# 32 more token columns leave the dense expert products of a PEER layer

**Profile.** The page is one execution under the profiler, slowest core; times in us unless marked ns, Lnnn a source line. Parts: engine busy times, 40 slices in busy tenths (PEclk is TensorE's granted clock), DMA queues, the critical chain, the costliest instruction groups (busy, mean ns, idle before and its releaser), DMA issues. The chain is left out here.

```text
span 3652.9 us, 58356 instructions
## 1 busy us (share of the span) xinstructions
PE 3478.7 (95%) x22668; PEld 3291.4 (90%) x22668; DVE 2002.7 (55%) x3924; ACT 1066.8 (29%) x1164; POOL 2086.9 (57%) x1667
## 2 busy tenths in 40 slices
PE   6999987889989999999999999998999999999997
PEld 6988854558989999999999999998999999999997
DVE  7831223234126897864454544443666666666665
ACT  4111132343223232333333333332222222222222
POOL 2533316004443457766666666665877777777773
PEclk9999989999999999999999999999999999999998
DMA  4598878663331236777777777777877877878773
GB/s 152 193 364 314 333 286 279 216 234 119 117 123 70 81 117 231 283 272 273 302 282 271 273 289 291 275 273 268 309 291 290 299 298 292 301 282 307 296 293 136
DMA packets 257979, 910.81 MB, mean 249 GB/s; under 512 B 98401, under 2 KB 131682, under 8 KB 179426
## 3 DMA queue, kind: packets, MB, share of 16 engines
q1 hardware_dynamic: 178386, 557.38, 42.8%
q0 software_dynamic: 36864, 268.45, 17.8%
q10 hardware_dynamic: 42576, 83.07, 6.1%
HBM read 828.34 MB, written 78.12 MB: 248 GB/s over the span
## 5 line engine op out<-in xcount | busy, mean ns | idle before, releaser
L127 POOL TENSOR_TENSOR wl<-raw,wh 128x512 fp32r<-128x512 f32 x1280 | 1758.2, 1405 | 1177.7 <-ACT wh L121 1177.2
L121 ACT ACTIVATE wh<-raw 128x2048 fp32r<-128x2048 f32 x324 | 620.7, 1916 | 2057.1 <-PE acc L1854 721.9
L1852 PE MATMUL acc<-vh,wh 128*128 128x392 f32 x2048 | 703.7, 344 | 27.5 <-DVEq L1910 14.1
L1516 PE MATMUL acc<-hh,wh 128*128 128x392 f32 x2048 | 709.8, 347 | 3.7 <-POOL wl L127 3.7
L1517 PE MATMUL acc<-hl,wh 128*128 128x392 f32 x2048 | 698.5, 341 | 0.0
L1853 PE MATMUL acc<-vl,wh 128*128 128x392 f32 x2048 | 696.5, 340 | 0.0
L1518 PE MATMUL acc<-hh,wl 128*128 128x392 f32 x2048 | 696.1, 340 | 0.0
L1854 PE MATMUL acc<-vh,wl 128*128 128x392 f32 x2048 | 695.7, 340 | 0.0
L145 PE MATMUL acc<-hh,wh 128*128 128x256 f32 (+1 forms) x1920 | 547.1, 285 | 9.5 <-DVE tt L425 6.1
L146 PE MATMUL acc<-hl,wh 128*128 128x256 f32 (+1 forms) x1920 | 544.5, 284 | 0.0
L147 PE MATMUL acc<-hh,wl 128*128 128x256 f32 (+1 forms) x1920 | 542.7, 283 | 0.0
(11 more groups left out here) (338 smaller groups left out, 3644.6 us busy)
## 6 DMA issues: line engine op xcount, KB each, us to landing
raw<-units SPq DMA_DIRECT2D x324, 1024.0 KB, 4.9
kr<-cache_k SPq DMA_DIRECT2D x128, 512.0 KB, 6.6
vr<-cache_v SPq DMA_DIRECT2D x128, 512.0 KB, 5.9
expert_acts<-ast ACTq DMA_DIRECT2D x128, 196.0 KB
expert_gates<-gs ACTq DMA_DIRECT2D x14, 1792.0 KB
a<-expert_acts SPq DMA_DIRECT2D x32, 784.0 KB
g<-expert_gates SPq DMA_DIRECT2D x32, 784.0 KB
output_steps<-qo ACTq DMA_DIRECT2D x16, 288.0 KB, 7.6
```

The source lines that it names most:

```text
L121: act.activation(m.wh[s][:, :, :], m.raw[s][:, :, :], ACT.Copy).then_inc(m.hi_done, 1)
L127: x = pool.tensor_tensor(m.wl[s][:, part, :], m.raw[s][:, part, :], m.wh[s][:, part, :].bitcast(F32), ALU.subtract)
L1516: pe.matmul(o, m.wh[s][:, k, :], m.hh[:, k, NA:T], start=(k == 0), stop=False)
L1852: pe.matmul(o, m.wh[s][:, 4 * e + d, :], vh[gg][:, e, :], start=(e == 0), stop=False)
```

**Timings so far.**

| what | value |
| --- | --- |
| median of 3 runs | 3651.08 us (3650.06 to 3653.28) |
| span of the profiled execution | 3652.9 us (one of these executions, its own record) |
| TensorE matmul busy | 3478.7 us, 95% |
| TensorE weight load busy | 3291.4 us, 90% |
| VectorE busy | 2002.7 us, 55% |
| ScalarE busy | 1066.8 us, 29% |
| GpSimd busy | 2086.9 us, 57% |
| DMA packets, bytes | 257979, 910.81 MB |
| q0 (software, the row gathers) | 36864 packets, 268.45 MB, 17.8% of 16 engines |

**Task.**

```python
def block(hb):                       # hb: 128 tokens
    q = (hb @ w_q).astype(jnp.float32).reshape(PEER_BLOCK, PEER_HEADS, 2, PEER_HALF)
    s = jnp.einsum('thcd,hckd->thck', q, keys)
    s1, i1 = lax.top_k(s[:, :, 0], PEER_TOPK)
    s2, i2 = lax.top_k(s[:, :, 1], PEER_TOPK)
    ...
    top_s, top_p = lax.top_k(cand_s, PEER_TOPK)
    idx = jnp.take_along_axis(cand_i, top_p, axis=-1)
    gate = jax.nn.softmax(top_s, axis=-1)
    u = u_tab[idx]
    act = jax.nn.gelu(jnp.einsum('thkd,td->thk', u, hb).astype(jnp.float32))
    v = v_tab[idx].astype(jnp.float32)
    return jnp.einsum('thk,thkd->td', gate * act, v).astype(h.dtype)
```

**Change tried.** Another 32 columns (NX) leave the dense products, so ND goes from 392 to 360. Their 128 rows each are gathered in quarters: four partitions hold one token's four quarters of 512 values (SEG = 4), so a gather takes 128 pieces of 2 KB. The four partial dot products are added by one matmul with a 0/1 matrix. The dense columns are in three tiles of 120 rather than four of 98; gates are made in 90 batches rather than 98, the last one 18 units before the end of stage_e; the gates of eight expert blocks are loaded at once; ScalarE makes the high part in two halves, so that GpSimd begins after the first.

```diff
 def split_hi(m, act, u, s, pair, used=None):
...
-    act.activation(m.wh[s][:, :, :], m.raw[s][:, :, :], ACT.Copy).then_inc(m.hi_done, 1)
+    for k in range(0, KT, KT // 2):
+        act.activation(m.wh[s][:, k:k + KT // 2, :], m.raw[s][:, k:k + KT // 2, :], ACT.Copy).then_inc(m.hi_done, 1)
 def split_lo(m, pool, u, s):
-    pool.wait_ge(m.hi_done, u + 1)
     for k in range(0, KT, KT // 4):
+        if k % (KT // 2) == 0:
+            pool.wait_ge(m.hi_done, u * 2 + (1 + 2 * k // KT))
         part = slice(k, k + KT // 4)
...
 NA = P
-ND = T - NA
-DT, DW = 4, ND // 4
-BW = 28
+NX = 32
+SEG = P // NX
+DX = D // SEG
+N0 = NA + NX
+ND = T - N0
+DT, DW = 3, ND // 3
+BW = 24
...
 def gathers_by(e):
-    return min(HK, max(0, (e - 8) * 11 // 10))
+    return min(HK, max(0, (e - 9) * 9 // 8))
+def gathers_x_by(e):
+    return min(HK, max(0, (e - 11) * 8 // 7))
+def dots_x_by(e):
+    return min(HK, max(0, (e - 14) * 8 // 7))
...
# stage_e, GpSimd, after the row gathers of unit e
+                for k in range(gathers_x_by(e), gathers_x_by(e + 1)):
+                    if k >= GX:
+                        pool.wait_ge(S["x_dotted"], k - GX + 1)
+                    pool.indirect_dma_start(out=ugx[k % GX][:, :], out_offset=None, in_=ins["expert_u"].rearrange("e (s n) -> (e s) n", s=SEG),
+                                            in_offset=bass.IndirectOffsetOnAxis(ap=m.idxx[:, k:k + 1], axis=0)).then_inc(ugx_in[k % GX], 16)
...
# stage_e, TensorE
-                    pe.matmul(o, m.wh[s][:, k, :], m.hh[:, k, NA:T], start=(k == 0), stop=False)
+                    pe.matmul(o, m.wh[s][:, k, :], m.hh[:, k, N0:T], start=(k == 0), stop=False)
...
+            pe.wait_ge(S["x_dotted"], HK)
+            pe.matmul(m.acc[:, 0, 1, 0:HK], m.xsel[:, 0:P], actx[:, :], start=True, stop=True).then_inc(S["x_summed"], 1)
...
# stage_e, VectorE
+            def dot_x(k):
+                dve.wait_ge(ugx_in[k % GX], 16 * (k // GX) + 16)
+                dve.scalar_tensor_tensor(ugx[k % GX][:, :], ugx[k % GX][:, :], 1.0, hq[:, :], ALU.mult, ALU.mult, accum_out=actx[:, k:k + 1]).then_inc(S["x_dotted"], 1)
...
# stage_f: loads of gates
+        def load_gates(sp, i):
+            sp.wait_ge(S["weighed"], i * 2 + 2)
+            sp.dma_start(m.gates[:, :, :, :].rearrange("p b e n -> p b (e n)"), m.gD[:, :, ds(i * (2 * GRP) + 2 * GRP, 2 * GRP), :].rearrange("b p e n -> p b (e n)")).then_inc(m.gates_in, 16)
...
# stage_f, GpSimd, after the row gathers of unit j
+                for k in range(rows_x_by(j), rows_x_by(j + 1)):
+                    if k >= GX:
+                        pool.wait_ge(S["x_added"], k - GX + 1)
+                    pool.indirect_dma_start(out=vgx[k % GX][:, :], out_offset=None, in_=ins["expert_v"].rearrange("e (s n) -> (e s) n", s=SEG),
+                                            in_offset=bass.IndirectOffsetOnAxis(ap=m.idxx[:, k:k + 1], axis=0)).then_inc(vgx_in[k % GX], 16)
...
# stage_f, VectorE
-                        x = m.xt[:, 4 * n + d, NA:T]
+                        x = m.xt[:, 4 * n + d, N0:T]
...
+            def add_row_x(k):
+                dve.wait_ge(vgx_in[k % GX], 16 * (k // GX) + 16)
+                    dve.scalar_tensor_tensor(yx[:, :], vgx[k % GX][:, :], m.wx[:, k:k + 1], yx[:, :], ALU.mult, ALU.add).then_inc(S["x_added"], 1)
```

More of the change, by code:

```diff
@@ L1312 @@
 NA = P
-ND = T - NA
-DT, DW = 4, ND // 4
-ROWS = (NA,) + (DW,) * DT
-BW = 28
+NX = 32
[4 more added lines that the diff above has]
+DT, DW = 3, ND // 3
+TILES = 2 + DT
+ROWS = (NA, P) + (DW,) * DT
+BW = 24
 NB = ND // BW
 BB = BW // 4
+RUN = DW // BW
+SPAN = RUN * BB + 2
+E0 = 16
 NEG = -3.0e38
@@ L1350, in stage_e @@
+    m.first_acts = at("a40", [P, GRP, ND], off=first); m.gates = at("g8", [P, NB, 2 * GRP, BW], off=first + GRP * ND * 4)
+    m.first_end = first + 3 * GRP * ND * 4
     assert m.first_end <= m.top
-    ast = at("ast", [P, 2, ND]); gt = at("gt", [P, 3, ND])
+    hq = at("hq", [P, DX]); ugx = [at(f"ugx{j}", [P, DX]) for j in range(GX)]
+    rs = at("rs2", [P, T], off=m.top - GX * DX * 4)
+    ast = at("ast", [P, 2, ND])
     u0 = m.top
-    stg = at("stg2", [P, 2, T]); htok = at("htok", [P, D]); keysT = at("keysT", [P, 16, P])
+    stg = at("stg2", [P, 2, T]); stgx = at("stgx", [P, 2, P]); htok = at("htok", [P, D]); keysT = at("keysT", [P, 16, P])
@@ L1354, in stage_e @@
     m.top = u0
     gs = [at(f"gs{j}", [P, P, BW]) for j in range(2)]
-    S = {n: sem("e_" + n) for n in "keys_in iota_in root_ready h_ready h_hi h_lo tok_turned tok_kept query_ready scored scores_kept head_taken chain idx_ready h_placed iota_placed best_shifted exps_ready choice_ready choice_turned keys_ready spread_done side_kept dotted dots_gelu gates_stored".split()}
+    S = {n: sem("e_" + n) for n in "keys_in iota_in root_ready h_ready h_hi h_lo tok_turned tok_kept query_ready scored scores_kept head_taken chain idx_ready h_placed iota_placed best_shifted exps_ready choice_ready choice_turned keys_ready spread_done side_kept dotted dots_gelu gates_stored x_turned x_kept x_dotted x_summed xsel_in".split()}
@@ L1357, in stage_e @@
     st = m.acts_stored
     ug_in = [sem(f"e_ugin{j}") for j in range(GW)]
-    batch_of = {8 * (b // BB) + 16 + b % BB: b for b in range(NB * BB)}
-    choice_of = {15 + 8 * j: j for j in range(DT)}
-    piece_of = {(11, 16, 24)[j - 1] + (1, 2, 2)[j - 1] * part: (j, part) for j in range(1, DT) for part in range(4)}
+    ugx_in = [sem(f"e_ugxin{j}") for j in range(GX)]
+    per = RUN * BB
+    batch_of = {E0 + SPAN * (b // per) + b % per: b for b in range(NB * BB)}
+    choice_of = {E0 - 1 + SPAN * j: j for j in range(DT)}
@@ L1362, in stage_e @@
+    piece_of = {SPAN * j - 12 + 4 * part: (j, part) for j in range(1, DT) for part in range(4)}
     with nc.Block() as block:
@@ L1373, in _ @@
             sp.wait_ge(S["gates_stored"], 16 * NB)
-            sp.dma_start(m.first_gates[:, :, :, :].rearrange("p b e n -> p b (e n)"), m.gD[:, :, 0:GRP, :].rearrange("b p e n -> p b (e n)")).then_inc(m.first_gates_in, 16)
+            sp.dma_start(m.gates[:, :, :, :].rearrange("p b e n -> p b (e n)"), m.gD[:, :, 0:2 * GRP, :].rearrange("b p e n -> p b (e n)")).then_inc(m.gates_in, 16)
         @block.gpsimd
@@ L1406, in _ @@
             keep_tokens(3)
+            act.wait_ge(S["x_turned"], 1)
+            act.activation(hq[:, :], m.aux[:, 0, :], ACT.Copy).then_inc(S["x_kept"], 1)
             def keep_scores(i):
@@ L1449, in _ @@
                         act.activation(m.aux[:, g, :], htok[:, 512 * g:512 * g + 512], ACT.Copy).then_inc(S["h_placed"], 1)
[L1450 to L1453, removed]
+                if e == 8:
+                    act.wait_ge(S["best_shifted"], TILES)
+                    act.activation(tv[:, 0:2, :, :], tv[:, 0:2, :, :], ACT.Exp).then_inc(S["exps_ready"], 1)
+                    act.activation(tv[0:DW, 2:TILES, :, :], tv[0:DW, 2:TILES, :, :], ACT.Exp).then_inc(S["exps_ready"], 1)
                 if e in choice_of:
@@ L1491, in first_queries @@
                             pe.matmul(o, m.wl[j][:, k, :], m.hh[:, k, c0:c0 + n], start=False, stop=False)
+                for k in range(KT):
+                    q, c = k // (KT // SEG), k % (KT // SEG)
+                    mm = pe.matmul(m.aux[NX * q:NX * q + NX, 0, P * c:P * c + P], m.xt[:, k, NA:N0], m.ident[:, :], start=True, stop=True)
+                mm.then_inc(S["x_turned"], 1)
                 for j in range(2):
@@ L1505, in scores @@
                     pe.matmul(m.aux[:, 2 * s + 1, 0:P], stg[:, s, 0:NA], key, start=True, stop=True)
+                    pe.matmul(m.aux[:, 2 * s + 1, P:2 * P], stgx[:, s, :], key, start=True, stop=True)
                     for t in range(DT):
-                        mm = pe.matmul(m.aux[0:DW, 2 * s, P * t:P * t + P], stg[:, s, NA + DW * t:NA + DW * t + DW], key, start=True, stop=True)
+                        mm = pe.matmul(m.aux[0:DW, 2 * s, P * t:P * t + P], stg[:, s, N0 + DW * t:N0 + DW * t + DW], key, start=True, stop=True)
                     mm.then_inc(S["scored"], 1)
@@ L1515, in dense @@
                 for k in range(KT):
-                    pe.matmul(o, m.wh[s][:, k, :], m.hh[:, k, NA:T], start=(k == 0), stop=False)
-                    pe.matmul(o, m.wh[s][:, k, :], m.hl[:, k, NA:T], start=False, stop=False)
-                    mm = pe.matmul(o, m.wl[s][:, k, :], m.hh[:, k, NA:T], start=False, stop=(k == KT - 1))
+                    pe.matmul(o, m.wh[s][:, k, :], m.hh[:, k, N0:T], start=(k == 0), stop=False)
+                    pe.matmul(o, m.wh[s][:, k, :], m.hl[:, k, N0:T], start=False, stop=False)
+                    mm = pe.matmul(o, m.wl[s][:, k, :], m.hh[:, k, N0:T], start=False, stop=(k == KT - 1))
                 mm.then_inc(m.mm_done, 1)
@@ L1539, in _ @@
             pe.wait_ge(S["tok_kept"], 4)
+            pe.wait_ge(S["x_kept"], 1)
             unit_matmuls(m, pe, U_PQ + 2, 0, m.hh, m.hl, 0)
@@ L1549, in _ @@
             dense(1, 1)
-            with pe.Fori(0, 7) as i:
```

(112 more changed lines are left out.)

43 lines of the change are left out of this document (27 added, 16 removed).

**Estimate beforehand.** The prediction took TensorE to bound both expert stages, with GpSimd's work slightly larger in stage_f. It summed 3651 - 90 - 8 - 3 - 77 = 3473, plus 5 us for waits: 3478 us, range 3445 to 3530.

**After the run.** The edit saved 2.2% of the run time.

| what | before | after |
| --- | --- | --- |
| median | 3652.18 us (3650.06 to 3655.02, 4 runs) | 3570.86 us (3567.09 to 3679.17, 4 runs) |
| span of the profiled execution | 3652.9 us | 3565.3 us |

The ratio is 0.9775, with a 95% interval of 0.976 to 0.9791: faster by 2.2%. The run at 3679.17 us had a granted clock of 0.88 where the others had 0.98, and is not in the ratio; without it the median after is 3570.1 us. The forecast was 3478 us, with a range of 3445 to 3530, so the kernel gained about half of what was forecast.

A forecast was written before the change was run, and what follows sets the result against it.

The forecast's parts named there:

- TensorE bounds both stages: Both expert stages: TensorE sets the pace, busy 400 of 400 us in stage_e and 394 of 400 in stage_f.
- a matmul costs 0.455 ns per column: Dense products of both stages: 0.164 us per matmul at 360 columns, 7.87 us per unit instead of 8.57.
- the first table's stage gains 98 us: Stage_e: 90 us from narrower matmuls over 128 units, plus 8 from eight fewer batches of gates.
- the hand-over between the two stages gives 3 us: End of stage_e, where TensorE idles 14 us while last results are stored and finished: may give 3 us.
- the high part in halves lets GpSimd begin 1 us earlier: Stage_f: starting after half a high part cuts 1 us between TensorE's release and the low part, keeping about 7 us.
- the second stage runs at 8.15 us per unit: Stage_f: 8.15 us per unit instead of 8.75, 0.6 less.
- GpSimd's 8.1 us of work: Stage_f, per unit: splits of 5.67 us and 2.15 gathers at 1.14 us each, more than TensorE's 7.87 us.
- the 77 us forecast for this stage: Stage_f: total gain of 77 us from 0.6 us less per unit.
- The strongest way to the other side: Both stages: costly 2 KB DMA pieces bring rows late, 9.0 us per unit, about 3700 us; chance of slower overall 0.05.
- The forecast's rate when full: DMA: about 375 GB/s when full, from 296 GB/s at share 0.79; stage_f would ask for 345 GB/s, 0.92 of it.

**Why the prediction was wrong.**

The main cause: the change gives GpSimd and VectorE more work in the stage of the second table, and this work collides. A sum of one quarter row has two inputs in SBUF. When it falls beside GpSimd's subtractions (the low parts of the weights, in runs of four), it mostly waits for the end of one of them: 104 of the 127 sums do, 57 of them for the last of a run. It takes 2.6 us on average over the stage instead of 0.74. And GpSimd has next to no gap left, since it issues twice as many gathers: its idle time before the subtractions fell from 84.2 to 17.6 us of 400. So the stage takes 1120.8 us as before (1119.3), with matmuls that are 8% cheaper. With one gather and one sum in place of 128 each, all else as changed, it takes 1030.5 us and the kernel 3480.77, not 3570.86.

- That TensorE bounds both stages and that a matmul costs 0.455 ns per column, so 0.164 us at 360: right for the cost of a matmul, which measured 0.165 us, and for the first table's stage. In the second stage TensorE no longer set the pace: it idled for 30 of 400 us.
- That the first table's stage gains 98 us (90 by the width, 8 by fewer batches of gates): nearly right, it gained 81.5. In its middle TensorE is busy for all of 400 us and runs 2532 matmuls for 2355. Part of what is missing lies at its start: between 1400 and 1600 us TensorE is busy for 192.5 us where it was for 200, and the trace puts 7.8 us of waits between 1290 and 1600 us down to low parts that GpSimd had not finished.
- That the hand-over between the two stages gives 3 us: wrong but small, it cost 1.3 us more. The time up to the first dense matmul fell by 8.6 us, which the forecast did not have; no run looked into this.
- That the high part in halves lets GpSimd begin 1 us earlier: right in size. A half takes ScalarE 1.05 us where the whole took 1.92.
- That the second stage runs at 8.15 us per unit, because GpSimd's 8.1 us of work is the largest sum: this step failed. It ran at 8.74 us (732 groups of three matmuls, 16 to a unit, in 400 us), so the 77 us forecast for this stage did not come. The sum for GpSimd was not far off: in the same 400 us it spent 254.1 us on the subtractions, 106.7 on issuing gathers and 20.3 in the gaps before them, 8.3 us per unit, with its own waits for VectorE in it. What was left out was VectorE: the forecast took no term at all for the new sums, and took each engine's work as if it did not depend on the other's. VectorE is busy for 372 of 400 us after the change, 8.1 us per unit. Its additions free the PSUM that TensorE writes to next and stand behind the quarter-row sums in its order; 21 of TensorE's 30 us of idle time wait for them, 8.5 for GpSimd.
- The two engines' shares were told apart by runs. With the sum's second input in PSUM its time fell to 741 ns and the kernel took 3536.95 us, 34 less. Without the second kind of gather, but with the sums, it took 3517.48 us, 53 less. With both edits it took 3490.49 us, 80 less. With half of GpSimd's subtractions left out and everything else in place it took 3466.9 us, and TensorE was never idle in the middle of the stage.
- The strongest way to the other side was the DMA, with 9.0 us per unit and about 3700 us. It was not the cause. With pieces of 512 bytes instead of 2 KB the kernel took 3570.7 us, the same, and with half of the subtractions the DMA carried 359 GB/s with TensorE at full pace. The forecast's rate when full, about 375 GB/s, was not contradicted. The price was loose as well: 9.0 us for each of 256 units is 2304 us, where the two stages took 2314 before, so it does not lead to 3700 us by itself.

The collision could be read from the kernel before. Its operations with two SBUF inputs (L1883, L1879, the low parts and products of the activations) and the sums of whole rows (L1890), between 2700 and 3100 us, with GpSimd's subtractions ahead of them:

```profile
L127 POOL TENSOR_TENSOR wl<-raw,wh 128x512 fp32r<-128x512 f32 x184 | 261.2, 1451 | 84.2 <-ACT wh L121 84.1
...
L1890 DVE SCALAR_TENSOR_TENSOR aux<-vg,w,aux 128x2048 f32<-128x2048 f32 x50 | 117.7, 2355 | 76.8 <-DMA vg<-expert_v,idx 76.5
...
L1883 DVE TENSOR_TENSOR vl<-a,vh 128x1568 fp32r<-128x1568 f32 x12 | 33.2, 2768 | 0.0
L1879 DVE TENSOR_TENSOR a<-a,g 128x1568 f32<-128x1568 f32 x12 | 25.2, 2102 | 15.6 <-DMA g<-expert_gates 15.6
```

The products and low parts had means of 2102 and 2768 ns over 1568 elements, and the shortest of each in the whole trace took 1786 and 1784 ns, the longest 2755 and 6812. The sums of whole rows, with one PSUM input, stayed within 2343 to 2359 ns. A new operation with both tensors in SBUF beside a GpSimd that was busy for 308 of 400 us had to be priced like the products and low parts.

The Trainium skill's page "GPSIMD Engine Reference", section "8. Key points", states that GpSimd shares its SBUF interfaces with VectorE and contends with VectorE instructions that have two SBUF inputs. By that rule, the new sum would wait and the same sum with a PSUM input would not, and the runs agree: 739 to 6180 ns against 731 to 750.

**What to carry to other kernels.**

Before a gather with a sum of its own is added to a pipeline, ask where both inputs of the sum lie: with two in SBUF, its time beside a busy GpSimd was set by GpSimd's work and not by its length (0.74 us became 2.6). When TensorE's work per step is cut, add up the new step of every helper engine, and count GpSimd and VectorE's operations with two SBUF inputs as if they stood in one queue. An operation whose minimum and maximum in a trace lie far apart may be waiting for something that the profile counts as busy time: look at what the other engines finish just before it ends.

**What the runs showed of the hardware.**

- Of the 127 sums with two SBUF inputs in the changed kernel, 104 took more than 0.76 us, and each of these ended 0.55 to 0.56 us after one of GpSimd's subtractions (about 1.26 us each, four in a row) had ended. They often waited past the one in progress: 57 ended after the fourth, and the longest took 6.18 us for 0.74 us of work.
- In the second stage GpSimd's issue of a gather of 128 rows took 0.93 to 0.97 us, whether the pieces were 8 KB, 2 KB or 512 bytes, when no VectorE operation with two SBUF inputs was under way at its start. In the changed kernel one was under way at the start of 71 of the 128 gathers of whole rows. These took 1.22 to 2.20 us, 1.37 on average; the other 57 took 0.94 to 0.96. For the gathers of whole rows the other runs divide in the same way. So the collision lengthens the issuing of gathers as well as the subtractions; no run varied this alone.
- The DMA carried 359 GB/s over 400 us at a share of 0.93, while TensorE ran without a gap.
